# Expert weights loaded as neighbouring rows: one 8 KB run per partition and chunk

**Trace summary.** One profiled execution on the slowest core, in us unless ns is written; L12 is line 12 of the kernel. 1 busy time (PEld: TensorE's weight loads), 2 busy tenths in 40 slices (PEclk: granted clock), 3 DMA queues, 4 the chain that ended last, 5 costly groups with the idle time before them and its releaser, 6 DMA issues.

```text
span 2321.5 us, 34065 instructions
## 1 busy us (share of the span) xinstructions
PE 2047.8 (88%) x13945; PEld 1622.1 (70%) x13945; DVE 1252.2 (54%) x1777; ACT 1034.3 (45%) x1392; POOL 376.5 (16%) x371
## 2 busy tenths in 40 slices
PE   4899979999998999879999749999998997899995
PEld 3687434457886887577777628786788996777774
DVE  2375102255445334368888653925554655688884
ACT  2332422333125333437777533254324444677772
POOL 3056000002420000011111110910132000111110
PEclk9898979869999999979999959999999997899997
DMA  8535667500001342249999935562000672899994
GB/s 245 132 107 146 192 206 222 188 1 2 2 2 55 91 109 73 73 152 378 389 387 393 334 101 103 100 121 67 2 3 2 145 182 91 291 376 362 392 392 158
DMA packets 248305, 392.82 MB, mean 169 GB/s; under 512 B 8046, under 2 KB 131204, under 8 KB 248048
## 3 DMA queue, kind: packets, MB, share of 16 engines
q1 hardware_dynamic: 232512, 339.76, 46.7%
q0 software_dynamic: 14640, 47.99, 5.9%
q10 hardware_dynamic: 1024, 3.22, 0.4%
HBM read 369.84 MB, written 21.10 MB: 168 GB/s over the span
## 4 chain that ended last, share of the span: by engine, by line
PE 67%; DMA 14%; DVE 8%; ACT 5%; issue 4%; POOL 1%; ACTq 0%; DVEq 0%; SPq 0%; POOLq 0%
PE bank L827 34%; DMA W<-in_moe_w_gate_dram 8%; PE bank L811 3%; DVE W_R L2236 2%; PE bank L1323 2%; PE bank L1060 2%; PE bank L1039 2%; PE bank L1325 2%; PE bank L1324 2%; PE bank L1139 2%; DMA W<-in_w_in_dram 2%; DMA T<-h_rows,slot_tok 2%; PE bank L1144 2%; PE bank L852 2%; PE bank L879 1%
## 5 line engine op out<-in xcount | busy, mean ns | idle before, releaser
L827 PE MATMUL bank<-T_R 128*128 128x512 f32 (+1 forms) x1792 | 525.0, 361 | 59.4 <-DVE T_R L1865 34.7
L2236 DVE TENSOR_TENSOR W_R<-W,T_R 128x2048 fp32r<-128x2048 f32 x192 | 430.7, 2285 | 16.3 <-ACT T_R L1750 14.7
L1750 ACT ACTIVATE T_R<-W 128x2048 fp32r<-128x2048 f32 x192 | 367.4, 1918 | 137.9 <-DMA W<-in_moe_w_gate_dram 61.9
L827 PEld LDWEIGHTS bank<-T_R 128*128 128x128 f32 x1792 | 335.8, 197 | 111.4 <-issue 46.1
L827 PE MATMUL bank<-T_R,W_R 128*128 128x512 f32 (+1 forms) x1088 | 387.3, 356 | 0.0
L827 PEld LDWEIGHTS bank<-T_R,W_R 128*128 128x128 f32 x1088 | 213.2, 196 | 26.5
L1323 PE MATMUL bank<-T_R 128*128 128x512 f32 x512 | 206.5, 403 | 18.3 <-DVE W_R L2236 18.3
L811 PE MATMUL bank<-C,T 128*128 128x128 f32 (+2 forms) x731 | 123.7, 310 | 107.8 <-DVE T L2367 34.8
L811 PEld LDWEIGHTS bank<-C,T 128*128 128x128 f32 (+2 forms) x731 | 94.7, 158 | 162.9 <-DVE T L2367 35.7
L1325 PE MATMUL bank<-T_R 128*128 128x512 f32 x512 | 200.9, 392 | 0.0
L1324 PE MATMUL bank<-W_R,T_R 128*128 128x512 f32 x512 | 200.5, 392 | 0.0
(11 more groups left out here) (262 smaller groups left out, 3215.3 us busy)
## 6 DMA issues: line engine op xcount, KB each, us to landing
W<-in_w_in_dram SPq DMA_DIRECT2D x64, 1024.0 KB, 11.2
W<-in_moe_w_gate_dram SPq DMA_DIRECT2D x64, 1024.0 KB, 8.8
W<-in_moe_w_up_dram SPq DMA_DIRECT2D x64, 1024.0 KB, 8.4
W<-in_moe_w_down_dram SPq DMA_DIRECT2D x64, 1024.0 KB, 7.7
W<-in_w_ada_dram SPq DMA_DIRECT2D x48, 1024.0 KB, 9.2
y_rows<-T POOLq DMA_DIRECT2D x32, 512.0 KB, 6.5
W<-in_w_out_dram SPq DMA_DIRECT2D x8, 1024.0 KB, 6.7
W<-in_w_branch_na_dram SPq DMA_DIRECT2D x4, 1024.0 KB, 5.3
```

The source lines that it names most:

```text
L827: last = mm(bank[b][:, TOK - w_:TOK], a_, r_, start=(k == 0), stop=(k == n - 1))
L1750: sc.activation(flat(hi_exp(C_, q)), flat(w_view(C_, 4)), ACT.Copy).then_inc(s_hi, 1)
L2236: ve.tensor_tensor(flat(lo_view(C_, 4)), flat(w_view(C_, 4)), flat(hi_exp(C_, q)), ALU.subtract).then_inc(s_lo, 1)
```

**Timings so far.**

- median of 3 runs: 2320.72 us (2317.17 to 2329.86)
- profiled execution, its own time: 2323.18 us
- its span, mean granted TensorE clock: 2321.5 us, 0.922
- TensorE matmul, VectorE, ScalarE, GpSimd busy: 88%, 54%, 45%, 16%
- DMA packets: 248305, 392.82 MB; under 2 KB 131204, under 8 KB 248048
- chain that ended last, by engine: PE 67%, DMA 14%, DVE 8%, ACT 5%, issue 4%
- chunk split, VectorE (L2236) and ScalarE (L1750): 2285 and 1918 ns each, 192 of each
- loads of gate, up, down chunks: issue to landing: 8.8, 8.4, 7.7 us

**Computes.**

```python
def grouped_moe(h, w_router, router_bias, w_gate, w_up, w_down):
    ...   # router: scores, the best group, top 2 in it -> combine (tokens x 16)
    hidden = jax.nn.silu(jnp.einsum('nd,edf->nef', tok, w_gate)) * jnp.einsum('nd,edf->nef', tok, w_up)
    hidden = hidden * combine.astype(h.dtype)[..., None]
    return jnp.einsum('nef,efd->nd', hidden, w_down).reshape(b, t, d)
```

**Modification.** A partition takes neighbouring weight rows in place of every 128th: eight of gate or up, four of down. A chunk of gate or up is still half of a partition's rows, now one run of 8 KB in memory where it was four of 2 KB. A chunk of down holds two whole rows per partition, all 1024 columns, where it held 512 columns of four rows. So the token rows and the hidden rows are turned from columns with a stride of 8 and of 4 words, and the down matmuls of either chunk go to both output banks, which are complete only with the second chunk; `y_out` waits for that.

```diff
 def gate_up(x_, s, q_):
-    load(q_, w.rearrange("e (k p) n -> p (e k) n", p=P)[:, 4 * (s % 2):4 * (s % 2) + 4, :], 4)
+    load(q_, w.rearrange("e (p k) n -> p (e k) n", p=P)[:, 4 * (s % 2):4 * (s % 2) + 4, :], 4)
 def down(x_, s, q_):
-    load(q_, w.rearrange("e (k p) n -> p (e k) n", p=P)[:, :, 512 * s:512 * (s + 1)], 4)
+    load(q_, w.rearrange("e (p k) n -> p (e k) n", p=P)[:, 2 * s:2 * s + 2, :], 2)
...
 def rows_turned(x_, x0):
+    row = flat(T[:, T_XROW + 2 * i:T_XROW + 2 * i + 2, :]).rearrange("s (p k) -> s k p", k=KT)
     for hf in range(2):
         for k in range(4):
-            last = tp(bank[2 + hf][:, P * k:P * k + P], T[:, T_XROW + 2 * i + hf, P * k:P * k + P])
+            last = tp(bank[2 + hf][:, P * k:P * k + P], row[:, 4 * hf + k, :])
...
 def hid_turned(x_, x0):
+    hid = T[:, T_HID + x0 % 2, :].rearrange("s (p k) -> s k p", k=4)
     for k in range(4):
-        last = tp(bank[4 + x0 % 2][:, P * k:P * k + P], T[:, T_HID + x0 % 2, P * k:P * k + P])
+        last = tp(bank[4 + x0 % 2][:, P * k:P * k + P], hid[:, k, :])
...
 def down_tiles(x_, i, c0, x0):
     for t_ in range(2):
-        if x0:
-            pe.wait_ge(e["y"], x_ * 2 + (e["n32"] + 2 * x0 + t_ - 1))
-        w_hi, w_lo = hi_exp(C_, q), lo_view(C_, 4)
-        for k in range(4):
-            h_hi, h_lo = T_R[:, T_HT + i, P * k:P * k + P], T_R[:, T_HT_LO + i, P * k:P * k + P]
-            mm(bank[6 + t_][:, :], h_hi, w_hi[:, k, :], start=(k == 0), stop=False)
-            mm(bank[6 + t_][:, :], h_hi, w_lo[:, k, :], start=False, stop=False)
-            last = mm(bank[6 + t_][:, :], h_lo, w_hi[:, k, :], start=False, stop=(k == 3))
+        w_hi, w_lo = (v_.rearrange("p (k m) n -> p k m n", k=2) for v_ in (hi_exp(C_, q), lo_view(C_, 4)))
+        for m in range(2):
+            if x0 and not t_:
+                pe.wait_ge(e["y"], x_ * 2 + (e["n32"] + 2 * x0 + m - 1))
+            for k in range(2):
+                h_hi, h_lo = (T_R[:, t0_ + i, P * (2 * t_ + k):P * (2 * t_ + k) + P] for t0_ in (T_HT, T_HT_LO))
+                mm(bank[6 + m][:, :], h_hi, w_hi[:, k, m, :], start=(t_ + k == 0), stop=False)
+                mm(bank[6 + m][:, :], h_hi, w_lo[:, k, m, :], start=False, stop=False)
+                last = mm(bank[6 + m][:, :], h_lo, w_hi[:, k, m, :], start=False, stop=(t_ + k == 2))
         last.then_inc(e["used"], 1)
...
 def y_out(x_, x0, t_):
-    act.wait_ge(e["used"], x_ * 6 + (e["n96"] + min(6 * x0 + 9, 6 * N_EXPERTS - 1) + t_))
+    act.wait_ge(e["used"], x_ * 6 + (e["n96"] + min(6 * x0 + 10, 6 * N_EXPERTS)))
```

**Outcome.** New time over old: 1.045, so slower.

The kernel after takes 2427.3 us (median of 4 runs, 2409.89 to 2435.05) against 2320.62 us before (2317.17 to 2329.86): ratio 1.045, interval 1.040 to 1.050. It is slower, and by much more than the forecast 2332 us.

What follows compares the result with a forecast made beforehand. The DMA was taken to bound the expert loop, with the gather chain beside it without slack. Eviction 1.0 us later, less 0.6 us faster landing, leaves 0.4 us x 28 = 11 us: 2332 us, range 2290 to 2372.

Steps and rivals of the forecast that it cites:

- two limits side by side: Expert loop: DMA bounds at 394 GB/s, share 1.05; the token-row gather's wait chain runs beside it with no slack.
- about 10 us: Gather of token rows: lands about 10 us after issue behind the previous expert's store; transposes start the moment it is there.
- shorten the landing by 0.6 us: Gather in the expert loop: a faster DMA shortens its landing by perhaps 0.6 us, leaving 0.4 us per expert.
- The moved eviction: Output evictions: first eviction, chunk split, second eviction, store and gather move 1.0 us later per expert, 28 us in all.
- The gain by the DMA's rate: Weight loads: descriptors of 8 KB instead of 2 KB give 5 to 10% more rate, gain capped at 30 us.
- the forecast's own measure: DMA rate per unit of share: 277 in a stretch with mostly 1 KB runs, 375 at 2 KB.
- The 1.06 us per expert that capped the gain: TensorE's idle time at an expert's first matmul, 1.06 us for each of about 28 steady experts, 30 us.
- the 17.8 us of the forecast: Strongest other side: gather over 1.5 us sooner, loop at TensorE's 17.8 us, about 2296 us; faster by over 0.5% 0.34.
- a stretch of 1 KB runs: Stretch with mostly 1 KB runs, 208 GB/s at share 0.75, from which the rate gain of bigger runs was read.
- The strided transposes: Eight transposes in 1.09 us on the gather chain, reading every eighth word; if slowed, some tenths of a us per expert.
- the forecast's likeliest case: Transposes on the gather chain: no added time from strided reads taken as likeliest.

**Why the prediction was wrong.**

**The main cause.** The longer runs of the weight loads make the gather of token rows land later, and that gather closes a loop with the output evictions, which the change also moved back. Three measurements show it. With late eviction and strided transposes held fixed, runs of 2, 4 and 8 KB for gate and up (4, 4 and 8 KB for down) gave 2337.8, 2384.8 and 2427.3 us, with the gather landing 8.3, 9.6 and 10.3 us after its issue. The rest of the loop takes 10.9 us, and 10.9 plus the landing is 19.2, 20.5 and 21.2 us, against measured periods of 19.0, 20.4 and 20.75 us per expert while the clock stayed up (layer 0). With the gather issued ahead of the output store, so that it depends on no eviction, the changed kernel took 2306.4 us. And the late eviction put alone into the kernel before cost 6 us (2325.6 us).

**What bounds the kernel: right.** The forecast named two limits side by side, the DMA's rate and the loop of eviction, store, gather, transposes and down matmuls, and said that the second had no slack. It became the limit: TensorE waited for the gather in each of nine experts in a row, 3.4 us in the mean, and one period of 20.92 us is the sum of that chain's pieces, to the hundredth. The "about 10 us" that the forecast read for the gather's landing was the longest of eleven in the kernel before; the median is 8.8 us, and TensorE waited for the gather there for 0.7 us in all between 1100 and 1300 us.

**The gather's landing: wrong, and in its direction. This is the step that failed.** The forecast took a faster DMA to shorten the landing by 0.6 us. It grew by 1.5 us, from 8.8 to 10.3 us. Of these landings the instruction that issues the gather takes 2.83 us in the kernel before and 1.51 us after, so behind that instruction the gather needs 8.8 us where it needed 6.0. More rate for the sum was read as more for each. Weight loads are issued from one queue (q1), the store and the gather from another (q0), and both are counted against the same 16 DMA engines. Packets, MB and share of the 16 engines' time, before and then after:

```profile
q1 hardware_dynamic: 232512, 339.76, 46.7%
q0 software_dynamic: 14640, 47.99, 5.9%
```

```profile
q1 hardware_dynamic: 158784, 339.76, 45.0%
q0 software_dynamic: 14640, 47.99, 5.5%
```

The packets of store and gather did not get slower themselves: 5.9% of 2321.5 us is 137 us, 5.5% of 2408.1 us is 132 us. So the added time lies between the packets, as far as shares over the whole kernel can show it. What each queue gets is best read where the gather is issued ahead of the store and the DMA is full with either length of runs: with 8 KB in place of 2 KB the loads of gate, up and down chunks land after 8.3, 8.2 and 7.0 us instead of 8.8, 8.4 and 8.1, and the gather after 11.8 instead of 8.7 us. The long runs favoured their own queue at the cost of the other. The Trainium skill says, in "DMA: Bandwidth & Descriptors", section "Queues, rings and completion order", that a DMA engine takes turns between its queues and drains a whole packet before it turns. By that rule, if a turn holds as many descriptors as before, a queue that brings four times the bytes per descriptor holds the engine longer per turn, and the runs agree in direction: the gather, in runs of 4 KB, lost with each doubling of the loads' runs; the store landed after 7.0, 7.8 and 7.4 us. How the engine grouped the descriptors no run here shows.

**The moved eviction: right place, wrong size, because it doesn't add.** The forecast charged 1.0 us per expert, 28 us. Alone it cost 6 us: the gather then landed 7.9 us after its issue instead of 8.8, and 10.9 us for the rest of the loop plus 7.9 is the 18.8 us that the expert took anyway. The store did come 1.2 us later, but the instruction that issues the gather became 1.23 us shorter (1.60 us instead of 2.83), as in both kernels it ended 0.80 to 0.86 us after the same chunk split on VectorE. With 8 KB runs the late eviction costs more than 1.0 us: from the start of the last down matmul to the store it is 3.7 us in the kernel after, and 1.4 us with the down chunks cut by columns. TensorE now reaches the down matmuls late, and behind them ScalarE first evicts one half, then splits a chunk for 1.90 us, then evicts the other half; before, the first eviction came in the middle of the down matmuls and the split overlapped their end. With the down chunks cut by columns again, so that the first half is evicted early, and gate and up still in 8 KB runs, the kernel took 2352.0 us. Each part alone is cheap, 6 us for the eviction, 33 us for the long runs of gate and up with the strided reads; together they cost 107 us. A sum of these two prices, 39 us, misses this, as a loop hidden behind another limit shows nothing until it is the longer of the two. The down chunks' own 8 KB runs came with the late eviction in the last step, and no run separates those two.

**The clock: left out.** A wait of 4.27 us for the gather was followed by transposes and six matmuls at 1.2 GHz (0.43 us each instead of 0.23), 1.6 us more in that expert; after a wait of 2.90 us it stayed at 2.4 GHz in one expert and was low in another. In the loop of layer 0 the period rose from 18.77 to 22.24 us. Half of the twelve periods kept a granted clock of 1.00 and took 20.75 us in the mean. So 2.0 us of the 3.5 us per expert are the loop itself, and 1.5 us come with the fallen clock, part of it by slower matmuls and part by gathers that landed later still. The forecast had no term for what a longer wait does to the matmuls behind it.

**The gain by the DMA's rate: right as a mechanism, hidden here.** The forecast gave 5 to 10% more rate and at most 30 us. With the gather out of the way the 8 KB runs moved 397 to 405 GB/s against 392 to 393 GB/s for the 2 KB runs, 1 to 3%, and the time was 2306.4 us against 2319.9 us, 13 us. By the forecast's own measure, GB/s per unit of DMA share, it is 401 to 405 against 373 to 374, 7 to 8%, though the kernel after has only 377 (332 at 0.88). The 1.06 us per expert that capped the gain was idle time of the weight loads; the matmuls waited 0.7 us there (7.2 us over ten experts), and at best the period fell by 0.9 us, from 18.66 to 17.75. How much rate the long runs could give is open, as TensorE, busy for 98 to 99% of these stretches, is the next limit: the shortest periods, 17.75 us, are its own work, the 17.8 us of the forecast. The rate was read from a stretch of 1 KB runs, and the step from 1 to 2 KB says little about that from 2 to 8 KB.

**The strided transposes: small.** The weight loads of the transposes went from 140 to 197 ns (188 ns where no transpose waits for its gather), and eight transposes on the chain from 1.09 to 1.16 us. The Trainium skill says, in "SBUF — State Buffer", section "Door 1: The DMA port swizzle", that reads which go on to a new 16-byte line each time pay a penalty; the 48 ns between 140 and 188 agree. Most of it is hidden behind the matmul part of the transposes, as the forecast's likeliest case had it: where no transpose waits, that part took 273 ns against 272 before.

**What to carry to other kernels.**

When transfers of two queues run side by side, a change to one is a change to the other: look for what small, dependent transfer shares the engines with the stream that is made bigger, and who waits for it. Find every closed loop that lies close behind the present limit and add up its pieces; its slack, and not the price of a step, says what a delay costs, and two delays in it can cost more than their single prices. Issue a gather when its buffer is free, not behind a store that it doesn't depend on: it cost nothing (2319.9 us) in the kernel before, and it made the change worth 13 us instead of a loss of 107.

**What was not expected of the hardware.**

- The landing of a 0.5 MB gather behind a 0.5 MB store rose with the length of the runs in the other queue, from 8.3 us (2 KB) to 9.6 (4 KB) and 10.3 us (8 KB), although the DMA's share in the steady loop of layer 0 fell along from 1.03 to 0.98 and 0.88. A DMA that is less busy in the mean served this queue more slowly.
- Runs of 8 KB moved 405 GB/s at a DMA share of 1.00, runs of 2 KB 392 at 1.05. The first is no upper bound, as TensorE was busy for 99% of that stretch.
- The instruction that issues the gather took 2.83 us in the kernel before and 1.51 us in the kernel after, with the same 128 rows. It goes by VectorE: of 203 gathers in the expert loops of the eight kernels, 196 were issued while VectorE split a chunk, and their instruction ended 0.80 to 0.86 us after that split ended, whether it took 0.98 or 3.06 us. The other seven took 0.94 to 1.03 us. That it waits for the split is read from this agreement; no run moved the split alone.
